# Another landing place for the keys' weight, an earlier place for the input's high parts, and head sums placed among the indexer's dots

## The edit

The keys' weight lands in `gatedT` and no longer in `WA`. ACT makes the eight high parts of the input after the copy of the second chunk's keys, once `hT` is whole. The 12 head sums are issued in pairs behind dots 4 to 14, the transpose of the sums behind dot 20, and ACT's three copies of them stand behind relus 16, 17 and 22. The indexer's query projection follows the transposes of the latents directly.

```diff
-        wa_kv = WA[:, 0:KT * KVD].rearrange("p (k n) -> p k n", k=KT)
+        w_kv = gatedT[:].rearrange("p k s -> p (k s)")[:, 0:KT * KVD]
+        wa_kv = w_kv.rearrange("p (k n) -> p k n", k=KT)
...
-            sp.dma_start(WA[:, 0:KT * KVD], t["w_kv"]).then_inc(sem("w_kv_loaded"), 16)
+            sp.dma_start(w_kv, t["w_kv"]).then_inc(sem("w_kv_loaded"), 16)
...
-            pe.wait_ge(sem("da_ready"), 1)
-            for c in range(TT):
-                for j, m in enumerate((tri_le, tri_gt, ones)):
-                    ins = pe.matmul(psum[3][...], m[:], da_sb[:, c, :], start=True, stop=True)
-            ins.then_inc(sem("sums_ready"), 1)
+            def head_sums(v):
+                c, j = v // 3, v % 3
+                if v == 0:
+                    pe.wait_ge(sem("da_ready"), 1)
+                ins = pe.matmul(psum[3][...], (tri_le, tri_gt, ones)[j][:], da_sb[:, c, :], start=True, stop=True)
+                if v == 3 * TT - 1:
+                    ins.then_inc(sem("sums_ready"), 1)
...
-            pe.wait_ge(sem("sums_taken"), 2)
-            pe.transpose(psum[3][:, 0:P], cs_sb[:], ident[:]).then_inc(sem("cs_turned"), 1)
             pe.wait_ge(sem("qi_ready"), IDX_HEADS // 2)
...
                     n += 1
+                    if n % 2 == 0 and 4 <= n < 16:
+                        head_sums(n - 4)
+                        head_sums(n - 3)
+                    if n == 20:
+                        pe.wait_ge(sem("sums_taken"), 2)
+                        pe.transpose(psum[3][:, 0:P], cs_sb[:], ident[:]).then_inc(sem("cs_turned"), 1)
...
                 act.activation(kvraw[:, c, :], psum[c][:, 0:KVD], ACT.Copy).then_inc(sem("kv_taken"), 1)
+                if c == 1:
+                    act.wait_ge(sem("hT_ready"), 2 * TT)
+                    for k in range(KT):
+                        act.activation(hH[:, k, :], hT[:, k, :], ACT.Copy).then_inc(sem("h_high"), 1)
...
-            split_h()
...
-            act.wait_ge(sem("sums_ready"), 1)
-            act.activation(ex_sb[...], psum[3][:, 0:3 * TT * SSM_HEADS], ACT.Exp).then_inc(sem("sums_taken"), 1)
-            act.activation(cs_sb[:], psum[3][:, 0:TT * SSM_HEADS], ACT.Copy).then_inc(sem("sums_taken"), 1)
             for j in range(IDX_HEADS // 2):
                 act.wait_ge(sem("qi_projected"), j + 1)
                 act.activation(qiT[:, j, :], psum[4 + j][:], ACT.Copy).then_inc(sem("qi_ready"), 1)
-            act.wait_ge(sem("cs_turned"), 1)
-            act.activation(cs_heads[:], psum[3][:, 0:P], ACT.Copy).then_inc(sem("cs_heads_ready"), 1)
+            act.wait_ge(sem("da_ready"), 1)
...
                     act.activation(relu[:, n % 2, ...], psum[4 + n % 4][...], ACT.Relu).then_inc(sem("dots_taken"), 1)
                     n += 1
+                    if n == 16:
+                        act.wait_ge(sem("sums_ready"), 1)
+                        act.activation(ex_sb[...], psum[3][:, 0:3 * TT * SSM_HEADS], ACT.Exp).then_inc(sem("sums_taken"), 1)
+                    if n == 17:
+                        act.activation(cs_sb[:], psum[3][:, 0:TT * SSM_HEADS], ACT.Copy).then_inc(sem("sums_taken"), 1)
+                    if n == 22:
+                        act.wait_ge(sem("cs_turned"), 1)
+                        act.activation(cs_heads[:], psum[3][:, 0:P], ACT.Copy).then_inc(sem("cs_heads_ready"), 1)
```

More of the change, by code:

```diff
@@ L781, in _ @@
                 ins.then_inc(sem("latents_turned"), 1)
-            pe.wait_ge(sem("da_ready"), 1)
-            for c in range(TT):
-                for j, m in enumerate((tri_le, tri_gt, ones)):
-                    ins = pe.matmul(psum[3][:, (j * TT + c) * SSM_HEADS:(j * TT + c + 1) * SSM_HEADS], m[:], da_sb[:, c, :],
-                                    start=True, stop=True)
-            ins.then_inc(sem("sums_ready"), 1)
+            def head_sums(v):
+                c, j = v // 3, v % 3
+                if v == 0:
+                    pe.wait_ge(sem("da_ready"), 1)
+                ins = pe.matmul(psum[3][:, (j * TT + c) * SSM_HEADS:(j * TT + c + 1) * SSM_HEADS], (tri_le, tri_gt, ones)[j][:], da_sb[:, c, :],
+                                start=True, stop=True)
+                if v == 3 * TT - 1:
+                    ins.then_inc(sem("sums_ready"), 1)
             pe.wait_ge(sem("latents_taken"), QT + RT + 1)
@@ L1183, in _ @@
                         act.activation(wq_high[:, w], w_q[:, w], ACT.Copy).then_inc(sem("wq_high"), 1)
-            def split_h():
-                for k in range(KT):
-                    act.activation(hH[:, k, :], hT[:, k, :], ACT.Copy).then_inc(sem("h_high"), 1)
             def unit_high(loads, u, high, src):
@@ L1221, in _ @@
                 ins.then_inc(sem("latents_taken"), 1)
-            act.wait_ge(sem("sums_ready"), 1)
-            act.activation(ex_sb[:].rearrange("p a c h -> p (a c h)"), psum[3][:, 0:3 * TT * SSM_HEADS], ACT.Exp).then_inc(sem("sums_taken"), 1)
-            act.activation(cs_sb[:], psum[3][:, 0:TT * SSM_HEADS], ACT.Copy).then_inc(sem("sums_taken"), 1)
             for j in range(IDX_HEADS // 2):
@@ L1237, in _ @@
                     n += 1
+                    if n == 16:
+                        act.wait_ge(sem("sums_ready"), 1)
+                        act.activation(ex_sb[:].rearrange("p a c h -> p (a c h)"), psum[3][:, 0:3 * TT * SSM_HEADS], ACT.Exp).then_inc(sem("sums_taken"), 1)
+                    if n == 17:
[3 more added lines that the diff above has]
+                        act.activation(cs_heads[:], psum[3][:, 0:P], ACT.Copy).then_inc(sem("cs_heads_ready"), 1)
             with act.Fori(0, KT // 2 - 1) as i:
```

## The program it belongs to

```python
h = rms_norm(x, norm1_g)
(z, xbc, dt_raw, sc_b, sc_c, sc_x, c_q, c_kv, k_idx, w_idx, g_a, g_b, g_c) = split(h @ w_in)
# state-space branch: decays from cumulative sums over chunks of 128 tokens
dt = softplus(dt_raw + dt_bias);  da = dt * -exp(a_log);  da_cs = cumsum(da within chunk)
# attention branch: indexer scores choose 128 keys of each query
c_q, c_kv, k_idx = rms_norm(c_q), rms_norm(c_kv), rms_norm(k_idx)
qi   = einsum("bqc,chd->bqhd", c_q, w_qidx)
dots = einsum("bqhd,bsd->bqhs", qi, k_idx)
score = einsum("bqhs,bqh->bqs", relu(dots), w_idx * scale)
sel = top_k(masked score)
# short convolution branch
y_b = (sc_b * causal_conv(sc_c * sc_x)) @ sc_w_out
```

## The kernel as it stood

| | |
|---|---|
| median of 3 runs | 1385.08 us (1378.92 to 1385.49) |
| the profiled execution's own time | 1377.98 us |
| span in the profile | 1376.2 us |
| PE / PE weight loads busy | 1265.0 us (92%) / 1004.6 us (73%) |
| DVE / ACT / GpSimd busy | 773.9 (56%) / 614.0 (45%) / 553.9 us (40%) |
| 0 to 40 us: PE, DVE, ACT, GpSimd busy | 26.75, 14.54, 7.35, 12.43 us |
| 90 to 120 us: the same | 24.41, 16.61, 14.03, 3.20 us |
| 120 to 150 us: the same | 30.00, 28.27, 9.20, 26.36 us |

### Profiler output for the unedited kernel

One profiled execution on the slowest core, in us unless ns is written; L12 is line 12 of the kernel. 1 busy time (PEld: TensorE's weight loads), 2 busy tenths in 40 slices (PEclk: granted clock), 3 DMA queues, 4 the chain that ended last, 5 costly groups with the idle time before them and its releaser, 6 DMA issues.

```text
span 1376.2 us, 17887 instructions
## 1 busy us (share of the span) xinstructions
PE 1265.0 (92%) x6223; PEld 1004.6 (73%) x6223; DVE 773.9 (56%) x1269; ACT 614.0 (45%) x911; POOL 553.9 (40%) x331
## 2 busy tenths in 40 slices
PE   6988999899899999999899999999975999999990
PEld 4856886555688878887688887888864788888870
DVE  3539920444596959687610104001545999999974
ACT  1334321555662526263322224223123788888861
POOL 3615997100137686877764443445401000000003
PEclk9989999999999999999999999999986999999995
DMA  6202320001223232321233223331656899999935
GB/s 226 73 2 83 101 91 31 28 28 56 86 83 138 77 127 73 138 77 62 82 102 107 91 91 122 122 128 71 277 201 249 341 409 420 411 414 412 402 128 199
DMA packets 37358, 218.78 MB, mean 159 GB/s; under 512 B 4032, under 2 KB 4544, under 8 KB 30400
## 3 DMA queue, kind: packets, MB, share of 16 engines
q1 hardware_dynamic: 33856, 205.59, 39.9%
q0 software_dynamic: 3456, 12.58, 2.5%
HBM read 201.84 MB, written 16.32 MB: 159 GB/s over the span
## 4 chain that ended last, share of the span: by engine, by line
PE 52%; issue 21%; DVE 15%; POOL 7%; DMA 2%; ACT 2%; SPq 0%; DVEq 0%; POOLq 0%; ACTq 0%
PE bank L756 6%; PE bank L758 6%; PE bank L757 6%; POOL unit L513 5%; PE bank L1092 4%; PE bank L1094 4%; PE bank L1093 4%; DVE arena L1632 2%; PE bank L1106 2%; PE bank L1108 2%; PE bank L1107 2%; DVE small L1630 2%; DVE arena L1681 2%; PE bank L720 2%; DVE arena L1693 1%
## 5 line engine op out<-in xcount | busy, mean ns | idle before, releaser
L513 POOL TENSOR_TENSOR unit<-arena,unit 128x1024 fp32r<-128x1024 f32 x56 | 138.8, 2482 | 140.2 <-ACT unit L1191 140.0
L756 PE MATMUL bank<-split_a,unit 128*128 128x512 f32 x416 | 165.4, 397 | 3.9 <-POOL unit L513 3.3
L758 PE MATMUL bank<-split_a,unit 128*128 128x512 f32 x416 | 162.6, 391 | 0.0
L757 PE MATMUL bank<-split_b,unit 128*128 128x512 f32 x416 | 162.5, 391 | 0.0
L1765 DVE MEMSET small<- 128x1 f32 x24 | 1.4, 59 | 233.3 <-PE bank L758 232.9
L1191 ACT ACTIVATE unit<-arena 128x1024 fp32r<-128x1024 f32 x56 | 59.2, 1058 | 137.1 <-PE bank L758 86.6
L679 POOL DMA_INDIRECT arena<-h_dram,token_of x16 | 17.1, 1067 | 240.2 <-PE bank L1077 211.6
L1092 PE MATMUL bank<-moe_hi,moe_hg 128*128 128x512 f32 x256 | 102.9, 402 | 4.0 <-DVE moe_hg L1937 2.0
L1094 PE MATMUL bank<-moe_w,moe_hg 128*128 128x512 f32 x256 | 101.2, 395 | 0.0
L1093 PE MATMUL bank<-moe_hi,moe_hg 128*128 128x512 f32 x256 | 100.7, 393 | 0.0
L1645 DVE CUSTOM_DVE_ANT_0 arena<-bank,arena 128x128 f32<-128x128 f32 (+3 forms) x64 | 30.6, 486 | 117.5 <-issue 117.2
(11 more groups left out here) (337 smaller groups left out, 3193.5 us busy)
## 6 DMA issues: line engine op xcount, KB each, us to landing
arena<-in_w_units SPq DMA_DIRECT2D x56, 512.0 KB, 3.5
WC<-in_w_ssm SPq DMA_DIRECT2D x40, 512.0 KB, 3.5
WA<-in_w_gate SPq DMA_DIRECT2D x8, 2048.0 KB, 13.3
WB<-in_w_up SPq DMA_DIRECT2D x8, 2048.0 KB, 11.6
WC<-in_w_down SPq DMA_DIRECT2D x8, 2048.0 KB, 11.6
gatedT<-in_w_gate SPq DMA_DIRECT2D x8, 2048.0 KB, 13.3
oT<-in_w_up SPq DMA_DIRECT2D x8, 2048.0 KB, 11.8
arena<-in_w_down SPq DMA_DIRECT2D x8, 2048.0 KB, 12.2
```

The source lines that it names most:

```text
L513: pool.tensor_tensor(low, src, high.bitcast(F32), ALU.subtract).then_inc(sem("unit_low"), 1)
L756: pe.matmul(bank, wh[:, w], high[:, k, :], start=first and k == 0, stop=False)
L757: pe.matmul(bank, wh[:, w], low[:, k, :], start=False, stop=False)
L758: ins = pe.matmul(bank, wl[:, w], high[:, k, :], start=False, stop=last and k == KT - 1)
```

## On the chip

The edit saved 0.97% of the run time.

The changed kernel takes 1365.75 us (median of 7 runs, 1364.41 to 1370.8). The kernel before, run beside it, takes 1379.05 us (7 runs, 1376.83 to 1385.49). The ratio is 0.9903 with a 95% interval of 0.9884 to 0.9921, so about 13.3 us less, and between 10.9 and 16.0. The profiled execution took 1365.75 us, its span is 1364.0 us: 12.2 less than the span before.

What follows compares the result with a forecast made beforehand. A PE, ACT and DVE chain bounds the path to the short-convolution tiles, then PE is full. Gains of 2.5 and 4.1 or 9.0 us, less 0.7 for copies, total 5.9 or 10.8, mean 8.3: 1376 us, range 1368 to 1382.

Steps and rivals of the forecast that it cites:

- the second term: Indexer's query projection starts right behind the latents, head sums moved among dots: 6.9 us less, 4.1 or 9.0 by the clock.
- the branch that came true: At the indexer's projection, shorter PE idle keeps the full clock: 9.0 us gained there, held about equally likely as half clock.
- The low branch: 10 us of half clock wholly under the indexer's projection, 10.4 us becoming about 15: gain 4.1 us, about equally likely.
- the first term: Between key projections and query products, PE's 2.52 us idle goes because ACT makes the high parts earlier: 2.5 us less.
- the full-clock total: Whole gain if PE keeps full clock through the indexer's projection: 10.8 us, held about as likely as 5.9.
- The way named as the strongest to slower: cs_dram stores and third tile's weight loads issue some 15 us later, stalling PE and GpSimd; 10 us stall gives 1387.

## Review

### Why the prediction missed: the clock was averaged and the base was high

The main cause of the outcome is that PE reaches its full stage, the seven short-convolution tiles, 12.16 us earlier in the profiled execution (103.03 for 115.19 us), and the whole span is 12.2 us shorter; over 7 runs each the kernel took 13.3 us less (10.9 to 16.0). Set apart from 0.47 us that vary at the start of the kernel, 11.69 us are made up of: 2.75 from the earlier high parts, 1.82 less waiting for `da_sb` (the input of the head sums, which DVE makes), 5.14 of head sums gone from the path, 2.07 from the full clock in the indexer's projection, less 0.09 in the dots. The clock's share is larger than the 2.07: with PE's idle time ahead of them filled with matmuls of the identity in the kernel before, the same head sums took 2.79 us at full clock, so 2.35 of their 5.14 were half speed too, 4.4 us of clock in all.

- That PE's idle time between the key projections and the query products would go once ACT could make the input's high parts early, 2.5 us: right. The part measured 2.75. With the keys' weight and the high parts changed alone the kernel took 4.1 us less (ratio 0.997, 0.9953 to 0.9986); its tile stage started 3.98 us earlier, of which 1.2 was a shorter stretch of half clock.
- That the indexer's projection would start right behind the latents, 6.9 us earlier: right, 6.96. With the head sums moved among the dots alone the kernel took 6.3 us less (0.9954, 0.994 to 0.9969), while its tile stage started 8.89 earlier.
- That three ACT copies and the head sums would cost the dots 0.7 us: too much. The 24 dots took 15.83 us after and 15.74 before. DVE, which adds the relus to the score, took 15.95 us from its first step on the dots to its last in both (88.41 to 104.36 us, and 100.60 to 116.55 before), so ACT's copies held up no step of it that shows.
- **The step that failed is the clock's part of the second term, with the base next to it.** The second term (head sums off the path) was taken as 4.1 or 9.0 us, by whether the clock would fall under the projection, at even odds, and the forecast used the mean, near 6.55. The term measured 6.96 + 2.07 = 9.03 us: the clock held 1.00 from the latents through the dots. With the wait for `da_sb` put back in the changed kernel, and PE idle for 3.30 us instead of 1.47, the clock fell during that idle time and the projection took 13.09 us in place of 10.57. With the same wait, but PE kept busy through it, the projection took 10.57 again and the tile stage was behind by the 1.81 us of waiting only. The times agree: 1373.84 us with the wait (ratio 0.9954, 0.994 to 0.9969), 1370.26 with it filled (0.9923, 0.9906 to 0.9939), and 0.9903 for the changed kernel. So in these executions the end of the long idle time is what gave the clock back. As a rule it is less firm, with one trace of each kernel. In all three kernels with 3.3 us of unfilled idle time the clock fell, for 6.8 or 10.2 us. Of the three with 1.47 us it held in two; in the third, which has the head sums in one block ahead of the dots but the same work up to the projection, it fell for 3.4 us, costing 1.69. And with the idle time of the kernel before filled and its head sums left in place, it fell at their end for 3.4 us, while that block ahead of the dots was followed by no fall. So the full clock of the changed kernel, the branch that came true, was in part luck. The low branch's 10 us of half clock wholly under the projection never occurred: with the wait put back the clock was down for 6.8 us, part of it while PE waited, and the projection lost 2.52 us where 4.5 to 5 had been reckoned.
- The predicted time also stood on a base that was too high. 1376 came from 1385.08 us, the median of three runs, less 8.3. The median of the same kernel over 7 runs is 1379.05, and over 26 runs of a later comparison 1379.29. The base is the larger part of the miss: 6 us, where the gain was 5 us short (8.3 forecast, 13.3 measured). Of those 5, about 2.5 are the clock taken at the mean, 0.6 the copies, 0.25 the first term, and 1.6 are the difference between the times and the traces up to the tile stage. With the full-clock total of 10.8 us on the better base the forecast would have been about 1368; the range of 1368 to 1382 began 2.3 us above the 1365.75 that was measured.
- The way named as the strongest to slower, late stores of the turned sums and weight loads queued behind them, a stall of 10 us, did come as far as the lateness: the stores are issued at 102.68 us and the third tile's first load at 105.75, 2.7 us behind the tile stage's start, where the load had been 12.5 us ahead of it. It cost PE nothing: in the changed kernel PE is busy for all of every window from 104 to 116 us. ACT did wait 5.1 us for the load, and started its high part at 109.28. GpSimd comes to that weight only after its own work on the first tile, at 114.39, 11.36 us behind the stage's start against 11.40 before (126.59 - 115.19).

The rows of the changed kernel's timeline for SyncE and GpSimd that show this:

```profile
102.68 2.69 SPq L362 DMA_DIRECT2D cs_dram<-cs_heads  x4
105.75 0.99 SPq L349 DMA_DIRECT2D WC<-in_w_sc  x2
```

```profile
114.39 4.78 POOL L514 TENSOR_TENSOR sc_unit<-WC,sc_unit 128x1024 fp32r<-128x1024 f32 x2 [0.27 <-POOL gatedT L551]
```

- That every microsecond gained ahead of the tile stage would reach the end: right for the two kernels compared, 12.16 and 12.2 us, but helped by a like clock behind it. The kernels that differ only ahead of the tile stage do not take the same time behind its start, and most of the difference is time at half clock there (summed over windows of 4 us, one execution each; the last column takes off half of the time at half clock, which is what it would cost if PE set the pace throughout):

| kernel | tile stage's start to end | at half clock there | less half of it |
|---|---|---|---|
| before | 1261.0 | 80.6 | 1220.7 |
| changed | 1261.0 | 80.2 | 1220.9 |
| only weight and high parts | 1260.5 | 77.1 | 1222.0 |
| only head sums among the dots | 1262.9 | 84.1 | 1220.8 |
| changed, wait put back | 1264.5 | 87.1 | 1221.0 |
| before, idle time filled | 1263.6 | 83.6 | 1221.9 |
| changed, wait put back and filled | 1266.7 | 90.4 | 1221.5 |
| changed, head sums in one block | 1262.5 | 80.8 | 1222.1 |

A spread of 6.1 us shrinks to 1.4. The timed runs vary in the same way: of the 26 of the kernel before, the two fastest, 1376.69 and 1376.73 us, had a mean granted clock of 0.968 and 0.969, and the two slowest, 1384.81 and 1385.09, had 0.961.

What stays open: what besides idle time decides whether and how long the clock falls, there and further on, and the 1.4 us that the last column still spreads over. The latents' transposes, which stand ahead of the idle time in every one of these kernels, were not taken away in any. The two halves timed apart sum to 10.4 us against 13.3 together, which the intervals allow.

### To carry to other kernels

Look at the granted clock around every idle stretch of PE that lies on the path: here a wait of 1.8 us more brought with it another 2.1 us in the work behind it and made the short work between them nearly twice as long. One execution of each kernel shows what can happen there, not how often. Small matmuls that nothing waits for soon are best laid where PE already idles for another engine; 24 instructions laid between dots bound by DVE cost 0.09 us, and ahead of the dots 1.85. When two spans differ by a few microseconds, count the time at half clock in the work that both share before looking for another cause: here it was 77 to 90 us in the same text. And a base time for a forecast of 10 us should come from more than three runs when they spread by 6.6 us.

### What the runs showed of the hardware

- The granted clock was at half for 10.2, 6.8 or 3.4 us around the same work: 10.2 in the kernel before, 6.8 with the early high parts alone, though both had the 3.3 us of idle time and the same head sums; one trace of each cannot tell whether the length goes with the kernel or with the execution. The Trainium skill, page "TensorE: Matmul & The Clock Gate", section "What's actually happening", says that "the default state is throttled, and activity releases the throttle"; the trace agrees in this: in all five kernels in which the clock fell there, it returned under the projection's matmuls, between 79.8 and 90.3 us.
- The clock fell to half at 84 us in the kernel whose idle time had been filled, while PE's windows show it busy for 1.84 to 2.00 of every 2 us from 78 us on, at the end 2.79 us of head sums. Behind the same block of head sums ahead of the dots of the changed kernel, 88.29 to 90.98 us, it did not fall.
- A head sum (two instructions of 32 columns) starts every 0.22 us at full clock and every 0.43 at half, so even such small work goes with the clock: at half it takes nearly twice as long.
